# Gates made among the first convolution tiles, three top-k rounds moved into the ramp, branch weights on two semaphores

### What is the reference?

```python
# the index scores: each query keeps its top n_keep (128) keys
score = jnp.einsum('bqh,bqhs->bqs', wi_b, jax.nn.relu(logits)) * idx_scale
score = jnp.where(causal[None], score, -jnp.inf)
_, sel = lax.top_k(score, n_keep)
...
# the gated delta rule's operands
qkv = causal_conv_silu(jnp.concatenate([gq, gk, gv], axis=-1), conv_w)
cq, ck, cv = jnp.split(qkv, [GDN_QK_WIDTH, 2 * GDN_QK_WIDTH], axis=-1)
qg = l2_normalize(cq.reshape(B, S, GDN_HEADS, GDN_DK))
kg = l2_normalize(ck.reshape(B, S, GDN_HEADS, GDN_DK))
beta = jax.nn.sigmoid(gb)
g = -jnp.exp(a_log) * jax.nn.softplus(ga + dt_bias)
o = gated_delta_chunked(qg, kg, vg, g, beta)        # starts with gc = jnp.cumsum(g) inside chunks
...
y_a = dsa_attention(q, k, v, qi, ki, iw, n_keep).reshape(B, S, DSA_WIDTH) @ w_branch_dsa
y_b = (rms_norm(o, gdn_norm) * jax.nn.silu(z)).reshape(B, S, GDN_V_WIDTH) @ w_branch_gdn
merged = jax.nn.sigmoid(gate_a) * y_a + jax.nn.sigmoid(gate_b) * y_b
return merged @ w_out
```

### Which lines change?

The arithmetic of the gates (beta, g) moves from behind the last convolution tile to tiles 0 (VectorE), 1 (ScalarE) and 2 (VectorE); the product of their prefix sums goes behind tile 4's index heads. Of the top-k rounds, three fewer stand beside tiles 10 and 11, and three more in the ramp. The attention half of br0 signals a semaphore of its own, on which "ya" waits; "yb" waits for the other half. The work done is the same.

```diff
--- before.py
+++ after.py
@@ -178,7 +178,7 @@
 
 def rounds_beside_conv(m):
 
-    return {4: 3, 5: 1, 6: 4, 7: 4, 8: 4, 9: 1, 10: 3, 11: 3}.get(m, 0)
+    return {4: 3, 5: 1, 6: 4, 7: 4, 8: 4, 9: 1, 10: 2, 11: 1}.get(m, 0)
 
 
 def rounds_in_step(n):
@@ -218,9 +218,11 @@
         if m == 0:
             plan.append((("small",), "v"))
         plan += [(("idx", 1 + n // H, n % H), "a") for n in (2 * m, 2 * m + 1)]
+        if m == 4:
+            plan.append((("gc",), "v"))
         plan += [(("norm", n), "v") for n in norms_at(m)]
     pair = lambda nm, c, who="v": [((nm, c, g), who) for g in range(2)]
-    plan += [(("z", 0), "a"), (("gc",), "v")] + [(("rbias",), "v")] + pair("gcb", 0)
+    plan += [(("z", 0), "a"), (("rbias",), "v")] + pair("gcb", 0)
     plan += [(("ktok", t), "a") for t in range(TB)] + pair("kk", 0)
     plan.append((("z", 1), "a"))
     plan += [(("vtok", t), "a") for t in range(TB)] + pair("qk", 0)
@@ -365,7 +367,7 @@
         WAT = {n: i for i, n in enumerate(WBLOCKS)}
         NW_BLOCKS = len(WBLOCKS)
 
-        WPARTS = {"small": 2, "br0": 2, "br1": 2}
+        WPARTS = {"small": 2, "br1": 2}
         WREADY = {}
         fill = [0, 0, 0]
         for n, k in zip(WBLOCKS, WSLOTS):
@@ -391,6 +393,7 @@
         gate_up_in = [sem(f"gate_up_in{n}") for n in range(RING)]
         down_in = [sem(f"down_in{n}") for n in range(RING)]
         rows_gathered = [sem(f"rows_gathered{n}") for n in range(2)]
+        branch_in = sem("branch_in")
         tile_stored = [sem(f"tile_stored{n}") for n in range(2)]
         (turned, h_scalar, h_vector, gu_done, silu_done, act_done, act_turned, act_back, down_done, out_scalar,
          out_vector, rows_stored, slots_set, experts_set, gate_up_ready, down_ready, gate_up_copied, down_copied,
@@ -541,8 +544,9 @@
                 elif name.startswith("br"):
                     u = int(name[2]) * 512
                     for k, w in enumerate((w_bd, w_bg)):
+                        half_in = branch_in if name == "br0" and k == 0 else done
                         sp.dma_start(dst[:, 4 * k:4 * k + 4, :], w.rearrange("(k p) n -> p k n", p=P)[:, :, u:u + 512])\
-                          .then_inc(done, 16)
+                          .then_inc(half_in, 16)
                 elif name.startswith("out"):
                     u = int(name[3]) * 512
                     sp.dma_start(dst, w_out.rearrange("(k p) n -> p k n", p=P)[:, :, u:u + 512]).then_inc(done, 16)
@@ -857,6 +861,14 @@
                     act.wait_ge(s["relu_used"], n - 1)
                 w = P * (n // H + 2)
                 took(name, act.activation(Xf[:, (n % 2) * 512:(n % 2) * 512 + w], bank(name)[:, 0:w], ACT.Relu))
+            def gate_exponentials():
+                act.wait_ge(s["gate_e"], 1)
+                act.activation(GSC["t1"], GSC["t0"], ACT.Exp, scale=-1.0).then_inc(s["gate_exp"], 1)
+                act.activation(GSC["beta"], small[:, :, 8:16], ACT.Exp, scale=-1.0).then_inc(s["gate_exp"], 1)
+                act.activation(small_in[:, 84:92], small_in[:, 84:92], ACT.Exp).then_inc(s["gate_exp"], 1)
+                act.wait_ge(s["gate_exp"], 1)
+                act.activation(GSC["t2"], GSC["t1"], ACT.Ln, bias=1.0).then_inc(s["gate_ln"], 1)
+
             act.wait_ge(s["cos_part"], 13)
             for m in range(12):
                 product_ready(act, ("conv", m))
@@ -875,6 +887,8 @@
                         .then_inc(s["square_set"], 1)
                 for n in (2 * m, 2 * m + 1):
                     relu(n)
+                if m == 1:
+                    gate_exponentials()
                 k = inverse_norms_at(m)
                 if k is not None:
                     act.wait_ge(s["norm_summed"], 4 * (k + 1))
@@ -888,12 +902,6 @@
                     act.activation(now(nm, c, g), now(nm, c, g), ACT.Exp, scale=-1.0 if nm == "E2" else 1.0)\
                         .then_inc(s["decay_set"], 1)
 
-            act.wait_ge(s["gate_e"], 1)
-            act.activation(GSC["t1"], GSC["t0"], ACT.Exp, scale=-1.0).then_inc(s["gate_exp"], 1)
-            act.activation(GSC["beta"], small[:, :, 8:16], ACT.Exp, scale=-1.0).then_inc(s["gate_exp"], 1)
-            act.activation(small_in[:, 84:92], small_in[:, 84:92], ACT.Exp).then_inc(s["gate_exp"], 1)
-            act.wait_ge(s["gate_exp"], 1)
-            act.activation(GSC["t2"], GSC["t1"], ACT.Ln, bias=1.0).then_inc(s["gate_ln"], 1)
             def take_z(t):
                 product_ready(act, ("z", t))
                 took(("z", t), act.activation(SZ[:, t, :], bank(("z", t)), ACT.Copy))
@@ -1245,6 +1253,27 @@
                     link(dve.tensor_tensor(scores(IW, b), scores(IW, b), scores(IS, b), ALU.is_equal))
                     link(dve.tensor_scalar(scores(IW, b), scores(IW, b), NEG, None, ALU.mult))
             rounds = [(b, r) for b in range(1, TB) for r in range(NKEEP // 8)]
+            def gate_sums():
+                dve.wait_ge(small_sem, 16 * 7)
+                link(dve.tensor_tensor(t3("t3"), small[:, :, 16:24], small_in[:, 92:100].unsqueeze(1).to_broadcast([P, TB, H]),
+                                       ALU.add))
+                dve.scalar_tensor_tensor(GSC["t0"], GSC["t3"], -1.0, GSC["t3"], ALU.mult, ALU.max).then_inc(s["gate_e"], 1)
+
+            def gate_factors():
+                dve.wait_ge(s["gate_exp"], 3)
+                link(dve.tensor_scalar(GSC["beta"], GSC["beta"], 1.0, None, ALU.add))
+                dve.reciprocal(GSC["beta"], GSC["beta"]).then_inc(s["beg_set"], 1)
+                dve.wait_ge(s["gate_ln"], 1)
+                link(dve.scalar_tensor_tensor(GSC["t3"], GSC["t3"], 0.0, GSC["t2"], ALU.max, ALU.add))
+                dve.scalar_tensor_tensor(t3("g"), t3("t3"), -1.0, small_in[:, 84:92].unsqueeze(1).to_broadcast([P, TB, H]),
+                                         ALU.mult, ALU.mult).then_inc(s["gbeta_set"], 1)
+
+            def gate_prefixes():
+                product_ready(dve, ("gc",))
+                took(("gc",), dve.tensor_copy(GSC["gc"], bank(("gc",))[:, 0:32]))
+                own(("gc",))
+                dve.sem_inc(s["gcum_set"], 1)
+
             turn = 0
 
             for m in range(12):
@@ -1265,27 +1294,18 @@
                     dve.reciprocal(NORMS[k], NORMS[k]).then_inc(s["norm_inverse"], 1)
                 for n in norms_at(m):
                     normalize(n)
+                if m == 0:
+                    gate_sums()
+                elif m == 2:
+                    gate_factors()
+                elif m == 4:
+                    gate_prefixes()
                 for _ in range(rounds_beside_conv(m)):
                     topk_round(*rounds[turn])
                     turn += 1
             own(("adac", 9))
             link(dve.scalar_tensor_tensor(acol[:, 1, :], mod[:, 24:32], 1.0, cols[:, R_PRE2:R_PRE2 + KD],
                                           ALU.add, ALU.mult))
-            dve.wait_ge(small_sem, 16 * 7)
-            link(dve.tensor_tensor(t3("t3"), small[:, :, 16:24], small_in[:, 92:100].unsqueeze(1).to_broadcast([P, TB, H]),
-                                   ALU.add))
-            dve.scalar_tensor_tensor(GSC["t0"], GSC["t3"], -1.0, GSC["t3"], ALU.mult, ALU.max).then_inc(s["gate_e"], 1)
-            dve.wait_ge(s["gate_exp"], 3)
-            link(dve.tensor_scalar(GSC["beta"], GSC["beta"], 1.0, None, ALU.add))
-            dve.reciprocal(GSC["beta"], GSC["beta"]).then_inc(s["beg_set"], 1)
-            dve.wait_ge(s["gate_ln"], 1)
-            link(dve.scalar_tensor_tensor(GSC["t3"], GSC["t3"], 0.0, GSC["t2"], ALU.max, ALU.add))
-            dve.scalar_tensor_tensor(t3("g"), t3("t3"), -1.0, small_in[:, 84:92].unsqueeze(1).to_broadcast([P, TB, H]),
-                                     ALU.mult, ALU.mult).then_inc(s["gbeta_set"], 1)
-            product_ready(dve, ("gc",))
-            took(("gc",), dve.tensor_copy(GSC["gc"], bank(("gc",))[:, 0:32]))
-            own(("gc",))
-            dve.sem_inc(s["gcum_set"], 1)
             product_ready(dve, ("rbias",))
             took(("rbias",), dve.tensor_tensor(small_in[:, 0:20], bank(("rbias",))[:, 0:20], small_in[:, 0:20], ALU.add))
             dve.tensor_tensor(wroute[:, :, :], wroute[:, :, :], acol[:, 1, :].unsqueeze(2).to_broadcast([P, KD, 20]),
@@ -1411,7 +1431,7 @@
             dve.wait_ge(s["egc_set"], 1)
             dve.scalar_tensor_tensor(GSC["nbgc"], GSC["beta"], -1.0, GSC["egc"], ALU.mult, ALU.mult)\
                .then_inc(s["beg_set"], 1)
-            for _ in range(9):
+            for _ in range(12):
                 topk_round(*rounds[turn])
                 turn += 1
             query_products(0)
@@ -1896,6 +1916,10 @@
                     rw = slice(64 * (h % 2), 64 * (h % 2) + 64)
                     w = P * (qb + 1)
                     end(mm(b[:, 0:w], IQ[rw, h // 2, qb * P:(qb + 1) * P], KI[rw, 0:w]))
+                if m == 4:
+                    b = begin(("gc",))
+                    pe.wait_ge(s["gbeta_set"], 1)
```

(7 more changed lines are left out.)

### What did one profiled run look like?

How to read it: one execution, slowest core, us unless ns; L and a number is a source line. 1 busy time by engine, 2 the same in 40 slices (tenths; PEclk the granted TensorE clock), 3 DMA queues, 4 the chain that set the end, 5 groups by cost and what they waited for, 6 DMA issues and landing times.

```text
span 1017.9 us, 15350 instructions
## 1 busy us (share of the span) xinstructions
PE 898.6 (88%) x5877; PEld 450.7 (44%) x5877; DVE 474.3 (47%) x1022; ACT 325.5 (32%) x650; POOL 159.0 (16%) x150
## 2 busy tenths in 40 slices
PE   1899999999989998988989799999983899999970
PEld 0544444333336565665666444444552333333420
DVE  2167746358986575636434430022236344443416
ACT  4133303333233344433344400001331244443432
POOL 0011101000005141411610000000001133333212
PEclk9999999999998999998989899999995899999995
DMA  9997552420200000020000514226405499998206
GB/s 279 306 329 247 174 175 79 165 83 4 79 1 1 2 3 2 2 84 2 3 1 2 208 41 165 82 83 217 155 21 200 134 309 333 311 310 306 71 34 247
DMA packets 92686, 133.60 MB, mean 131 GB/s; under 512 B 9284, under 2 KB 66876, under 8 KB 92104
## 3 DMA queue, kind: packets, MB, share of 16 engines
q1 hardware_dynamic: 84752, 122.77, 35.3%
q0 software_dynamic: 4608, 8.40, 2.3%
q10 hardware_dynamic: 3256, 1.47, 0.6%
HBM read 128.43 MB, written 12.58 MB: 139 GB/s over the span
## 4 chain that ended last, share of the span: by engine, by line
PE 80%; DVE 9%; DMA 4%; issue 3%; SPq 2%; ACT 2%; DVEq 0%; POOLq 0%; PEldq 0%; ACTq 0%
PE ps L1740 75%; SPq L529 2%; PE ps L2174 1%; PE ps L1749 1%; PE ps L1956 1%; DMA BIG<-in_w_ada 1%; DMA BIG<-in_w_in 1%; DVE IW L1243 1%; DVE BIG L1698 1%; DMA BIG<-token_rows 1%; DVE st L1242 1%; PE ps L2196 1%; DVE BIG L1308 0%; DVE BIG L1258 0%; DVE IS L1227 0%
## 5 line engine op out<-in xcount | busy, mean ns | idle before, releaser
L1740 PE MATMUL ps<-HT,BIG 128*128 128x512 f32 (+1 forms) x656 | 304.4, 606 | 4.2 <-DMA BIG<-in_w_in 3.0
L1740 PE MATMUL ps<-BIG,HT 128*64 (+1 forms) x836 | 228.4, 602 | 5.2 <-ACT HT L1053 3.5
L1740 PE MATMUL ps<-BIG 64*64 64x64 f32 (+9 forms) x1328 | 182.3, 336 | 26.0 <-ACT BIG L958 7.1
L1740 PEld LDWEIGHTS ps<-HT,BIG 128*128 128x128 f32 (+1 forms) x656 | 117.5, 189 | 145.3 <-issue 137.7
L1740 PEld LDWEIGHTS ps<-BIG 64*64 64x64 f32 (+3 forms) x1328 | 94.1, 156 | 106.6 <-issue 89.0
L1740 PEld LDWEIGHTS ps<-BIG,HT 128*64 128x64 f32 (+1 forms) x836 | 77.6, 147 | 139.8 <-issue 139.5
L747 POOL DMA_INDIRECT XN<-xs_rows,order x16 | 18.4, 1153 | 312.7 <-DVEq L1640 243.1
L1143 DVE SCALAR_TENSOR_TENSOR IW<-BIG,ccol,IW 128x256 f32<-128x256 f32 x112 | 58.0, 518 | 4.0
L1472 DVE TENSOR_TENSOR BIG<-BIG,ps 128x512 f32<-128x512 f32 x16 | 11.0, 688 | 94.7 <-PE ps L1740 94.7
L757 POOL DMA_INDIRECT token_rows<-XN,home x16 | 41.4, 2589 | 74.5 <-DVE XN L1666 51.0
L1740 PEld LDWEIGHTS ps<-X,BIG 64*64 64x64 f32 x992 | 32.9, 136 | 24.6 <-issue 15.2
(11 more groups left out here) (308 smaller groups left out, 1013.1 us busy)
## 6 DMA issues: line engine op xcount, KB each, us to landing
BIG<-in_w_ada SPq DMA_DIRECT2D x24, 1024.0 KB, 6.7
BIG<-in_w_in SPq DMA_DIRECT2D x12, 2048.0 KB, 8.9
BIG<-in_w_expert_gate SPq DMA_DIRECT2D x16, 1024.0 KB, 5.8
BIG<-in_w_expert_up SPq DMA_DIRECT2D x16, 1024.0 KB, 9.7
BIG<-in_w_expert_down SPq DMA_DIRECT2D x16, 1024.0 KB, 7.9
BIG<-in_w_out SPq DMA_DIRECT2D x2, 2048.0 KB, 7.9
BIG<-token_rows SPq DMA_DIRECT2D x4, 1024.0 KB, 8.2
X<-in_x SPq DMA_DIRECT2D x2, 1024.0 KB, 9.4
```

The costliest lines, as they stand in the source:

```text
L1740: return pe.matmul(o, a, b, start=first, stop=last)
```

### How long did it take before?

| what | value |
|---|---|
| time, median of 3 runs (lowest to highest) | 1019.64 us (1018.32 to 1022.06) |
| profiled execution: its own time, span | 1019.66 us, 1017.9 us |
| TensorE busy over the span | 898.6 us (88%) |
| VectorE, ScalarE, GpSimd busy | 474.3, 325.5, 159.0 us |
| chain that ended last, by engine | TensorE 80%, VectorE 9%, DMA 4% |
| granted TensorE clock, 290 to 300, 300 to 310, 310 to 340 us | 1.00, 0.53, 0.99 |
| granted TensorE clock, 570 to 576, 576 to 580, 580 to 584 us | 0.80, 0.50, 0.94 |
| branch weights br0: attention half, delta-rule half | issued at 567.9 and 568.3 us |
| last matmul of the chunk loop's tail ends | 570.7 us |
| gated outputs of the delta rule complete (VectorE L1462) | 580.8 us |
| one top-k round over 384 keys (L1242, L1243) | 1.25 us |

### What did the forecast say?

The prediction took TensorE to bound the kernel on both sides of each touched place. Its terms, 8.6 + 2.8 + 1.2 = 12.6 us less, led to a forecast of 1007.3 us, between 1004.5 and 1012.5.

### What happened to the run time?

Run time went down by 1.3%.

The changed kernel took 1007.37 us in the median of 4 runs (1003.74 to 1010.71), the kernel before 1020.85 us (1018.32 to 1022.39): 13.5 us less, ratio 0.987, 95% interval 0.984 to 0.990. The profiled execution took 1006.19 us, its span is 1004.3 us against 1017.9 us.

What follows compares the result with a forecast made beforehand.

Steps and rivals of the forecast that it cites:

- The wait and the clock behind it in the ramp: Ramp before the chunk loop: TensorE's idle time for the gates and the slow clock behind it go, 8.6 us less.
- by the same ratio: Ramp: the router bias, 3.58 us before, scaled like the decay products (3.64 to 2.08 us), estimated at 1.9 us.
- Three top-k rounds moved into the ramp: Ramp: they cost VectorE 3.8 us, hidden in its idle stretch of 8.25 us before the chunk loop's first subtraction.
- ScalarE's table loads beside the tiles, the way to a slower time: Convolution tiles: three loads (3.8 us) and gate waits stall TensorE, slow clock moves elsewhere: 1024 us; chance of slower 0.02.
- The branch weights' first half: Behind the chunk loop: the first branch products start 2.8 us earlier, since their half of the weights landed at 573.0.
- The step that missed: First branch products: a wait of only 2.3 us lets the clock stay up, up to 2.3 us more, 1.2 us counted.
- Everything behind moves along: Behind the first branch products: everything is released by them and moves with them, so the 12.6 us sum is kept.

### Why was the prediction right, and where one of its steps missed?

The prediction said 1007.3 us; the kernel took 1007.37 us in the first comparison (13.5 us less) and 1004.93 us in the second (15.5 us less). The main cause is the ramp: with the gates ready, TensorE goes from the first value product of z straight to the router bias, and the stretch from there to the chunk loop shrank from 46.67 to 37.89 us, 8.8 us. The gates' move alone, with everything else as before, gave a ramp of 37.90 us and 0.9915 of the time (0.9881 to 0.9949), 8.7 us less.

- **The wait and the clock behind it in the ramp, predicted 8.6 us: 8.8 us.** Between the z product and the decay products' end, 4.91 us of idle time and the prefix product's 0.42 us went. The router bias lost 1.72 us from its start to the next (3.51 to 1.79), the decay products 1.56 us (3.57 to 2.01). The prediction took 1.9 us for the router bias "by the same ratio" as the decay products; that ratio (2.08 to 3.64) gives 2.05 us, and 1.86 us was measured, so a slip of 0.15 us went the right way. The slow clock of the ramp (0.53 from 300 to 310 us before) was gone in all three profiles with early gates. TensorE: Matmul & The Clock Gate of the Trainium skill (section Terms) puts the penalty at the slow time times one minus the clock ratio, half of it at 1.2 GHz. The trace roughly agrees: the two groups took 7.08 us at a granted clock of 0.51 and 3.80 us at 1.00, 3.28 us less where half would be 3.54 us.
- **Three top-k rounds moved into the ramp, predicted to be hidden: they are.** VectorE's wait ahead of its first subtraction of the loop went from 8.25 to 4.49 us. They bring TensorE nothing either: the ramp with early gates is 37.90 us without them and 37.89 us with them. With the gates late they would have brought 3.46 us, since VectorE then reached the gates sooner.
- **ScalarE's table loads beside the tiles, the way to a slower time: no cost.** The two for the gates and the one back, 1.28 us each, fell into stretches that ScalarE had stood idle in the kernel before, 3.9 us (tile 2) and 5.4 us (tile 3); TensorE waited 1.5 us in the tiles, before 1.8 us. ScalarE: Activation LUTs of the Trainium skill (section What ACT_TABLE_LOAD costs) gives about 1283 ns for a load, as these rows do; it adds a drain of about 1380 ns, and here the copy before the third load ended at 207.43 us and the load began at 207.44 us, so no drain of that length stands in these rows.
- **The branch weights' first half, predicted 2.8 us earlier: 2.8 us.** TensorE waited 2.31 us in place of 5.10 us; nothing behind gave it back. With this part alone the stage behind the loop took 17.89 us in place of 21.22 us.
- **The step that missed: that a wait of 2.3 us, like waits of 1.9 us in the loop, should let the clock stay up** (up to 2.3 us, half of it in the sum). The slow clock came after it in all three profiles with that wait: the first branch products took 15.67, 15.67 and 16.98 us, against 14.00 us at full clock and 16.02 to 16.28 us behind waits of 5.1 to 5.4 us. The term was 0.6 us in two of them and -0.7 us in the third, against the 16.28 us of before. In the ramp it is the same: with only the rounds moved the wait was 1.75 us, and the clock fell all the same (0.57 from 298 to 306 us).
- **Everything behind moves along: yes, with scatter on top.** In the first profile after, the z product began 3.3 us earlier and the loop was 2.5 us longer. The lead is older than anything that was changed: a group of small products that began at 46.38 us in the kernel before began at 42.84 us here. The same kernel profiled again began it at 291.38 us, as before, and ran the loop in 229.22 us in place of 235.14 us. The two places that changed are worth 8.8 + 3.4 = 12.2 us in the first profile; the rest of the 13.5 us is scatter. In the second profile they are worth 8.8 + 2.1 = 10.9 us, and the loop was 3.4 us shorter than before.
- **The closeness of the total is luck.** The prediction's terms sum to 12.6 us; from 1019.64 us, the time of the kernel before that it had, that gives 1007.0 us and not 1007.3. The kernel before then measured 1020.85 us and the saving 13.5 us, and the two differences nearly cancel (1007.04 + 1.21 - 0.88 = 1007.37 us). What was right is the mechanism and the size of the ramp and of the earlier start.

What stays open: why the same waits of the loop bring the slow clock in one execution and not in the next.

### What carries over to other kernels?

A wait of the engine that bounds the kernel costs its length and the slow clock behind it: here 5.3 us of wait and product carried 3.3 us of slow matmuls. Count the second part as gained only where the wait goes away altogether; shortened to 1.75 or 2.3 us, it kept its slow stretch. No limit for a harmless wait follows from this: behind the wait of 1.66 us ahead of the second branch products the clock stayed up in all six profiles (14.00 us each), and behind a wait of 1.86 us in the second chunk of the loop it stayed up in four and fell in two. To take such a wait away, look for the first point where the small chain's inputs exist and put its pieces beside long products, one engine's part at a time, so that each finds the other's ready.

### What did the runs show of the hardware?

The chunk loop, the same 3392 matmuls, took 229.2 to 238.3 us in six profiles, and the more time it spent at the slow clock, the longer it was. In the trace's record of the clock that time was 10.2 us for the loop of 229.22 us, 13.7 us for 232.66, 23.9 us for 235.14, and 27.3 us for the three of 236.94, 237.09 and 238.28 us. From the first to the mean of the last three, 17.1 us more at half the clock made the loop 8.2 us longer, 0.48 us each on average; step by step it is uneven (3.4 us more from the first to the second made it 3.4 us longer, 10.2 us more from there to the third only 2.5 us). The drops are not the same in each profile: at one place of the second chunk, behind waits of 1.86, 0.44 and 1.24 us, the clock fell in four of the six and not in the kernel before nor in that with the gates alone. With the gates alone it fell at the next wait, of 1.96 us, and matmuls there ran at a granted clock of 0.50 from 400 to 408 us; in the kernel before it stayed up behind that wait too. Rows of the timeline of TensorE, first before, then after:

```profile
401.32 0.70 PE L1740 MATMUL ps<-BIG 64*128 64x256 f32 x4 [1.24 <-DVE X L1338]
401.96 1.12 PE L1740 MATMUL ps<-HT,BIG 128*128 128x512 f32 x2
```

```profile
389.20 0.89 PE L1760 MATMUL ps<-BIG 64*128 64x256 f32 x4 [1.24 <-DVE X L1358]
390.02 2.08 PE L1760 MATMUL ps<-HT,BIG 128*128 128x512 f32 x2
```

The same instructions behind the same wait took 1.12 us and 2.08 us. So a part worth 3 us is better judged by the length of its stage than by whole times. The ramp repeated within 0.1 us in the three profiles with early gates and differed by 0.4 us in the two with the old ramp, the stage behind the loop within 0.2 us except for one of 19.16 us beside 17.82 and 17.89. As for whole times, those of the kernel before ran from 1013.20 to 1026.23 us.
